# Expert stage of a two-layer decoder step: two buffers each for gathered rows and for results, with a VectorE copy ahead of the transposes

## The diff under test

`xg` and `ysb` become two buffers each, each with its own semaphore, and so do the one-column tables of row numbers. VectorE waits for a gather and copies the block to a fixed place (`rows_now`, over `wlru`), which the transposes then read; the copy for block n+2 stands between VectorE's second and third piece of work on block n. GpSimd issues four gathers at the start, then in each turn the gather of block n+4, once that buffer has been copied out, and the scatter of block n; it no longer waits for a gather to land before the next one. The loops of GpSimd, ScalarE and VectorE run in pairs of blocks, so a layer with an odd number of blocks has one empty block added, for which TensorE runs four one-column products.

```diff
-        slot_now = sb("slot_now", [P, 1], U32)
+        slot_now = [sb(f"slot_now{k}", [P, 1], U32) for k in range(2)]
         homes = sb("homes", [P, TABLE], U32)
-        home_now = sb("home_now", [P, 1], U32)
+        home_now = [sb(f"home_now{k}", [P, 1], U32) for k in range(2)]
...
-        xg = cut(ra, 0, 512)
-        ysb = cut(rb, 512, 512)
+        xg = [cut(ra, 0, 512), cut(rf, 4096, 512)]
+        ysb = [cut(rb, 512, 512), cut(rf, 4608, 512)]
+        rows_now = wlru[:, :]
...
+        gathered = [sem(f"gathered{k}") for k in range(2)]
+        y_stored = [sem(f"y_stored{k}") for k in range(2)]
...
+        def block_counts(eng):
+
+            even = eng.value_load(blocks[0:1, 66:67], min_val=0, max_val=DEPTH * (MAXBLK + 1))
+            pairs = (eng.value_load(blocks[0:1, 65:66], min_val=EXPERTS, max_val=MAXBLK) + 1) >> 1
+            return even, pairs
...
                 def reload_slot(g, s):
-                    over = sp.value_load(blocks[0:1, bass.ds(g * RING + (66 + s - RING + 1), 1)],
-                                         min_val=1, max_val=DEPTH * MAXBLK)
-                    sp.wait_ge(S["down_done"], over)
+                    over = sp.value_load(blocks[0:1, bass.ds(g * RING + (33 + s - RING + 1), 1)],
+                                         min_val=1, max_val=MAXBLK)
+                    sp.wait_ge(S["down_done"], over + done_before + L)
                     load_gate_up(g * RING + s, s)
                     load_down(g * RING + s, s)
 
@@ -554,13 +566,18 @@
                         reload_slot(g, s)
                 for s in range(EXPERTS % RING):
                     reload_slot(EXPERTS // RING, s)
-                total = sp.value_load(blocks[0:1, 98:99], min_val=1, max_val=DEPTH * MAXBLK)
-                sp.wait_ge(S["y_stored"], total * 16)
+                even, pairs = block_counts(sp)
+                here = sp.value_load(blocks[0:1, 65:66], min_val=EXPERTS, max_val=MAXBLK)
+                sp.wait_ge(y_stored[0], ((even >> 1) + pairs) * 16)
+                sp.wait_ge(y_stored[1], ((even >> 1) + (here >> 1)) * 16)
...
+                sp.wait_ge(S["xt_ready"], even + pairs * 2 + L + 1)
+                for k in range(2):
+                    sp.wait_ge(y_stored[k], ((even >> 1) + pairs) * 16)
+                    sp.wait_ge(gathered[k], ((even >> 1) + pairs + 2 * (L + 1)) * 16)
...
-                def hold():
-
-                    nc.gpsimd.tensor_tensor(sm[0:1, 211:212], cst[0:1, 0:1], cst[0:1, 0:1], ALU.mult) \
-                        .then_inc(S["held"], 1)
-
-                def scatter_rows(block, n):
-                    pool.wait_ge(S["y_ready"], n + L + 1)
-                    nc.gpsimd.tensor_tensor(sm[0:1, 212:213], cst[0:1, 0:1], cst[0:1, 0:1], ALU.mult)
-                    nc.gpsimd.tensor_copy(home_now[:, :], homes[:, block]).then_inc(S["home_copied"], 1)
-                    pool.wait_ge(S["home_copied"], n)
-                    nc.gpsimd.tensor_tensor(sm[0:1, 213:214], cst[0:1, 0:1], cst[0:1, 0:1], ALU.mult)
+                def pause(cell):
+
+                    nc.gpsimd.tensor_tensor(sm[0:1, cell:cell + 1], cst[0:1, 0:1], cst[0:1, 0:1], ALU.mult)
+
+                def next_slots(k, block):
+                    nc.gpsimd.tensor_copy(slot_now[k][:, :], slots[:, block]).then_inc(S["slot_copied"], 1)
+
+                def gather_rows(k):
                     nc.gpsimd.indirect_dma_start(
-                        y_halves, bass.IndirectOffsetOnAxis(ap=home_now[:, 0:1], axis=0), ysb, None,
+                        xg[k], None, h_halves, bass.IndirectOffsetOnAxis(ap=slot_now[k][:, 0:1], axis=0),
+                        bounds_check=2 * T - 1, oob_is_err=False) \
+                        .then_inc(gathered[k], 16)
+
+                def scatter_rows(k):
+                    nc.gpsimd.indirect_dma_start(
+                        y_halves, bass.IndirectOffsetOnAxis(ap=home_now[k][:, 0:1], axis=0), ysb[k], None,
                         bounds_check=4 * T - 1, oob_is_err=False) \
-                        .then_inc(S["y_stored"], 16)
-
-                def gather(block):
-                    nc.gpsimd.tensor_copy(slot_now[:, :], slots[:, block]).then_inc(S["slot_copied"], 1)
-
-                def gather_rows(n):
-                    pool.wait_ge(S["slot_copied"], n)
-                    hold()
-                    nc.gpsimd.indirect_dma_start(
-                        xg, None, h_halves, bass.IndirectOffsetOnAxis(ap=slot_now[:, 0:1], axis=0),
-                        bounds_check=2 * T - 1, oob_is_err=False) \
-                        .then_inc(S["gathered"], 16)
+                        .then_inc(y_stored[k], 16)
 
                 pool.wait_ge(S["table_ready"], L + 1)
-                gather(slice(0, 1))
-                before = pool.value_load(blocks[0:1, 66:67], min_val=0, max_val=DEPTH * MAXBLK)
-                if L > 0:
-                    pool.wait_ge(S["held"], before + 2 * L)
-                gather_rows(before + L + 1)
-                here = pool.value_load(blocks[0:1, 65:66], min_val=EXPERTS, max_val=MAXBLK)
-
-                def next_rows(n):
-                    pool.wait_ge(S["xg_used"], before + n + L + 1)
-                    pool.wait_ge(S["gathered"], (before + n + L + 1) * 16)
-                    pool.wait_ge(S["held"], before + n + 2 * L + 1)
-                    nc.gpsimd.tensor_tensor(sm[0:1, 212:213], cst[0:1, 0:1], cst[0:1, 0:1], ALU.mult)
-                    gather(bass.ds(n + 1, 1))
-                    gather_rows(before + n + L + 2)
-
-                next_rows(0)
-                with pool.Fori(1, here) as n:
-                    next_rows(n)
-                    scatter_rows(bass.ds(n - 1, 1), before + n)
-                total = pool.value_load(blocks[0:1, 98:99], min_val=1, max_val=DEPTH * MAXBLK)
-                scatter_rows(bass.ds(here - 1, 1), total)
-                pool.wait_ge(S["gathered"], (total + L + 1) * 16)
-                pool.wait_ge(S["held"], total + 2 * L + 1)
-                hold()
+                even, pairs = block_counts(pool)
+                for n in range(4):
+                    if n >= 2:
+                        pool.wait_ge(S["staged"], even + 2 * L + n - 1)
+                        pause(211)
+                    next_slots(n % 2, slice(n, n + 1))
+                    pool.wait_ge(S["slot_copied"], even + 4 * L + n + 1)
+                    pause(212)
+                    gather_rows(n % 2)
+                with pool.Fori(0, pairs) as p:
+                    for k in range(2):
+                        n = p * 2 + k
+                        pool.wait_ge(S["staged"], even + n + 2 * L + 3)
+                        pause(211)
+                        next_slots(k, bass.ds(n + 4, 1))
+                        pool.wait_ge(S["slot_copied"], even + n + 4 * L + 5)
+                        pause(212)
+                        gather_rows(k)
+                        pool.wait_ge(S["y_ready"], even + n + L + 2)
+                        pause(213)
+                        nc.gpsimd.tensor_copy(home_now[k][:, :], homes[:, bass.ds(n, 1)]) \
+                            .then_inc(S["home_copied"], 1)
+                        pool.wait_ge(S["home_copied"], even + n + 1)
+                        pause(214)
+                        scatter_rows(k)
+                for k in range(2):
+                    pool.wait_ge(gathered[k], ((even >> 1) + pairs + 2 * (L + 1)) * 16)
+                    pause(215 + k)
+                for k in range(2):
+                    pool.wait_ge(y_stored[k], ((even >> 1) + pairs) * 16)
+                    pause(217 + k)
...
-                    act.wait_ge(S["xg_used"], n)
+                    act.wait_ge(S["rows_turned"], n)
                     copy(xT, bank[0][:, :].rearrange("p (k h n) -> p k h n", k=4, h=2)).then_inc(S["xt_ready"], 1)
...
-                here = act.value_load(blocks[0:1, 65:66], min_val=EXPERTS, max_val=MAXBLK)
-                with act.Fori(0, here) as n:
-                    act.wait_ge(S["gu_done"], before + n + 1)
+                even, pairs = block_counts(act)
+                with act.Fori(0, pairs * 2) as n:
+                    act.wait_ge(S["gu_done"], done_before + n + L + 1)
                     fn(act1, bank[2][:, 0:P], ACT.Silu).then_inc(S["silu_done"], 1)
-                    rows_transposed(before + n + L + 2)
+                    rows_transposed(done_before + n + 2 * L + 2)
...
+                link(V.tensor_tensor(sm[:, 191:192], sm[:, 191:192], r_tab[:, 65:66], ALU.add))
+                link(V.tensor_scalar(r_pairs, iota[:, 0:32], 2.0, r_tab[:, 65:66], ALU.mult, ALU.is_lt))
+                link(V.tensor_reduce(sm[:, 192:193], r_pairs, AX_X, ALU.add))
+                link(V.scalar_tensor_tensor(sm[:, 190:191], sm[:, 192:193], 2.0, sm[:, 190:191], ALU.mult, ALU.add))
...
-                before = dve.value_load(blocks[0:1, 66:67], min_val=0, max_val=DEPTH * MAXBLK)
```

(105 more changed lines are left out.)

## The computation

```python
g_sel = jnp.argmax(g_logits, axis=-1)
...
top_v, top_i = lax.top_k(e_in, TOP_K)                      # TOP_K = 2, N_EXPERTS = 32, D_EXPERT = 256
w_sel = jax.nn.softmax(top_v, axis=-1) * g_prob[rows, g_sel][:, None]
idx = g_sel[:, None] * EXPERTS_PER_GROUP + top_i
gates = jnp.einsum('tk,tke->te', w_sel, jax.nn.one_hot(idx, N_EXPERTS, dtype=F32))
hg = jnp.einsum('td,edf->tef', t, lw['w_gate'])            # t: 576 tokens x 1024
hu = jnp.einsum('td,edf->tef', t, lw['w_up'])
a = jax.nn.silu(hg) * hu * gates[:, :, None].astype(hg.dtype)
y = jnp.einsum('tef,efd->td', a, lw['w_down'])
```

## The kernel as it stood

| | before |
|---|---|
| time, median of 3 (lowest to highest) | 1561.19 us (1554.81 to 1566.04) |
| span of the profiled execution | 1551.0 us |
| PE busy | 1248.0 us (80%) |
| DVE busy | 542.4 us (35%) |
| ACT busy | 359.1 us (23%) |
| POOL busy | 320.4 us (21%) |
| mean granted TensorE clock | 0.916 |
| chain that ended last | PE 56%, DMA 20%, DVE 9%, issue 6%, ACT 5% |
| of it, DMA `ra<-h_rows,slot_now` (the gather) | 19% |

### Profiler output for the unedited kernel

How to read it: one execution, slowest core, us unless ns; L and a number is a source line. 1 busy time by engine, 2 the same in 40 slices (tenths; PEclk the granted TensorE clock), 3 DMA queues, 4 the chain that set the end, 5 groups by cost and what they waited for, 6 DMA issues and landing times.

```text
span 1551.0 us, 22262 instructions
## 1 busy us (share of the span) xinstructions
PE 1248.0 (80%) x7203; PEld 755.2 (49%) x7204; DVE 542.4 (35%) x1345; ACT 359.1 (23%) x819; POOL 320.4 (21%) x729
## 2 busy tenths in 40 slices
PE   5999987779947887887499998787997578788881
PEld 4777644444443443444277765445446344344440
DVE  2275685321361111111526647642223411111115
ACT  4133323450201111111314323335211001111112
POOL 0011520000003333333102043100000133333430
PEclk9999999799958999999699999979995699999996
DMA  6310032231476889995532002331129499978835
GB/s 219 103 37 28 12 106 77 63 122 51 160 314 259 325 347 402 407 407 234 189 120 65 28 0 70 90 95 55 68 112 360 150 407 407 390 295 326 314 150 189
DMA packets 105047, 292.85 MB, mean 189 GB/s; under 512 B 15278, under 2 KB 36110, under 8 KB 104594
## 3 DMA queue, kind: packets, MB, share of 16 engines
q1 hardware_dynamic: 91570, 266.93, 46.4%
q0 software_dynamic: 13408, 25.04, 4.5%
HBM read 283.67 MB, written 27.09 MB: 200 GB/s over the span
## 4 chain that ended last, share of the span: by engine, by line
PE 56%; DMA 20%; DVE 9%; issue 6%; ACT 5%; POOL 2%; POOLq 1%; SPq 0%; DVEq 0%; ACTq 0%
DMA ra<-h_rows,slot_now 19%; PE bank L1550 14%; PE bank L1829 9%; PE bank L1900 5%; PE bank L1911 3%; PE bank L1882 3%; PE bank L1760 2%; PE bank L1582 2%; PE bank L1855 2%; PE bank L1676 1%; PE bank L1672 1%; PE bank L1782 1%; PE bank L1743 1%; PE bank L1645 1%; DVE x L1492 1%
## 5 line engine op out<-in xcount | busy, mean ns | idle before, releaser
L1550 PE MATMUL bank<-ra,rb 128*128 128x288 f32 (+1 forms) x896 | 222.5, 411 | 1.9 <-ACT ra L739 1.9
L1550 PEld LDWEIGHTS bank<-ra,rb 128*128 128x128 f32 (+1 forms) x896 | 169.1, 190 | 52.5 <-issue 3.4
L1485 DVE COPY rb<-bank 128x512 f32<-128x512 f32 x71 | 49.1, 692 | 234.3 <-DMA y_rows<-rb,home_now 178.6
L989 ACT ACTIVATE rb<-bank 128x128 f32<-128x128 f32 x71 | 19.7, 277 | 416.7 <-PE bank L1900 416.7
L1882 PE MATMUL bank<-cst,ra 128*128 128x128 f32 x292 | 48.8, 291 | 72.9 <-DMA ra<-h_rows,slot_now 72.9
L1900 PE MATMUL bank<-rg,rb 128*64 128x256 f32 x768 | 92.7, 396 | 8.1 <-issue 5.7
L1911 PE MATMUL bank<-re,rb 128*64 128x512 f32 x296 | 76.3, 639 | 14.2 <-DVE rb L1481 14.2
L1900 PE MATMUL bank<-re,rb 128*64 128x256 f32 x736 | 84.9, 384 | 2.6 <-issue 1.0
L700 POOL DMA_INDIRECT ra<-h_rows,slot_now x73 | 77.0, 1055 | 39.7 <-issue 39.7
L1479 DVE TENSOR_TENSOR rb<-rb,bank 128x128 f32<-128x128 f32 x71 | 20.5, 288 | 184.1 <-ACT rb L989 184.1
L1900 PEld LDWEIGHTS bank<-rg,rb 128*64 128x64 f32 x768 | 57.0, 143 | 53.5 <-issue 29.7
(11 more groups left out here) (357 smaller groups left out, 2021.9 us busy)
## 6 DMA issues: line engine op xcount, KB each, us to landing
rg<-in_w_moe SPq DMA_DIRECT2D x24, 2048.0 KB, 11.4
re<-in_w_moe SPq DMA_DIRECT2D x20, 2048.0 KB, 13.7
re<-in_w_moe SPq DMA_DIRECT2D x30, 1024.0 KB, 15.8
rg<-in_w_moe SPq DMA_DIRECT2D x24, 1024.0 KB, 13.9
rf<-in_w_moe SPq DMA_DIRECT2D x10, 2048.0 KB, 13.6
ra<-in_w_moe SPq DMA_DIRECT2D x10, 2048.0 KB, 14.0
rb<-in_win SPq DMA_DIRECT2D x28, 512.0 KB, 3.9
rb<-in_w_moe SPq DMA_DIRECT2D x10, 1024.0 KB, 13.3
```

Of the source, the lines that this page charges most:

```text
L1485: V.tensor_copy(ysb, bank[5][:, :]).then_inc(S["y_ready"], 1)
L1550: ins = mm(bk[:mrows, 0:HALF], win[:, n % 4, k, :mrows], hT[:, k, cols], start=k == 0, stop=k == KT - 1)
```

## On the chip

Change in run time: -2.9%.

| | before | after |
|---|---|---|
| time, median (lowest to highest) | 1560.33 us (1554.81 to 1566.04) | 1518.84 us (1514.42 to 1524.77) |
| ratio after / before | | 0.971, 95% interval 0.967 to 0.976 |
| the same, in five further rounds | 1566.5 us | 1511.5 us, ratio 0.968 (0.962 to 0.974) |
| span of the profiled execution | 1551.0 us | 1512.2 us |
| TensorE idle before the transposes of gathered rows | 72.9 us | 15.4 us |

The ratios are the recorded estimates with their intervals. The plain quotients of the medians beside them are 0.973 and 0.965.

The account below looks back on a forecast made before the run. The prediction took TensorE's wait for gathered rows, with one landing buffer, to bound the expert stage: 57 us won less about 5 added, so 1561 - 52 = 1509 us, between 1488 and 1534, with the weight stream as possible cap.

Parts of the forecast that it names:

- The wait for gathered rows: Expert stage: TensorE lost 72.9 us before the transposes, all to the gather; the second gather buffer takes this wait away.
- Its worth, 57 us: Expert stage: what removing TensorE's wait for gathered rows should win, 73 - 16 = 57 us.
- 49 places: Expert stage: the forecast's 49 TensorE waits for gathered rows, each with about 0.3 us that is not won.
- 16 for activation work that they hid: Expert stage: the part of the 73 us of waits not won, as the waits hid activation work.
- its 0.3 us: Expert stage: the part of each of 49 waits not won; wait shown 1.13 us, blocks 8.01 against 7.14 us.
- Split over the layers: Expert stages: some 28 us won in the first layer, some 25 us in the second.
- Weight stream as a cap: Expert stage: at 407 GB/s an expert and its rows need 8.4 us; DMA and TensorE about level ending first layer.
- Added work: Both layers: copy ahead of first block two or three us a layer, opening gathers, last waits, empty block; about 5 us.
- The second result buffer: Expert stage, VectorE: takes its wait for the scatter off its queue; no separate size given.
- The staging copy: Expert stage: one added VectorE copy of 128x512 per block, said to fit beside the 1.94 us of down products.
- The way to the other side: Expert stage: gathers landing in over 14 us make each block wait, 18 us more, 1579 us; slower given 0.03.

## Review

### Why the prediction was right, point by point

The main cause: under the full weight stream a gather and a scatter each took 6 us to land. With one buffer for each, two loops had to close once a block: GpSimd, gather and TensorE's transposes in 8.15 us, and GpSimd, scatter and VectorE's result copy in 7.9 us, where TensorE's own chain of work needs 7.14 us. Two buffers of each kind take both loops out. The two expert stages (from the first gate product to the last down product) fell from 569.0 to 514.4 us, by 54.6, and the time from 1560.33 to 1518.84 us (forecast: 1509 us, 1488 to 1534).

- **The wait for gathered rows: the right mechanism.** It fell from 72.9 us to the 15.4 us ahead of the layers' first blocks, and a wait in a row is not its worth: a block with 1.13 us of it was only 0.87 us longer than one without.
- **Its worth, 57 us: near the measured 54.6, in part by luck.** The forecast took 73 us of waits in 49 places less 16 for activation work that they hid. (49 times its 0.3 us is 14.7, not 16.) But two of the 49, 13.6 us, stand ahead of the layers' first blocks, where a second buffer does nothing: the changed kernel waits 15.4 us there. That leaves 59.3 us in 47 waits, worth about 47 us by the forecast's own 0.26 us of hidden work each, an estimate. In the other direction the forecast left out TensorE's clock: behind six of the waits the kernel before ran its down products at 3.2 to 3.6 us in place of 1.94, at a granted clock of 0.56 in the one looked at, 8.8 us in all, and the changed kernel never did. The two nearly cancel. No run parts the clock from the waits.
- **Split over the layers: right in the same way.** Forecast some 28 and 25 us, measured 28.8 and 25.9.
- **Weight stream as a cap, about level at the end of the first layer: right, and it costs next to nothing.** TensorE waited for weights once there, 0.90 us at the last expert, and with half the weight bytes (and one buffer of each kind) the first stage was no more than 0.7 us shorter. The weights' landing time rose (2 MB into `rg`: 11.8 to 16.0 us in the first layer), which the ring of six places took up.
- **Added work: about right.** Forecast 5 us. It was 3.9 us between routing and the first products and 0.4 us at the tail. The copy of each block, 0.43 us, hid beside the down products.
- **The second result buffer: its part was missed.** The forecast gave all 57 us to the gather buffer and said of the other only that it takes a wait off VectorE's queue. With the full change but one result buffer the kernel took 1549.46 us and its stages 546.1 us; with the full change but one gather buffer it took 1545.76 us and its stages 545.5 us. Each buffer taken back costs 31 to 32 us, and what is left is worth only about 23, where both are worth 54.6: when one loop is gone, the other holds the block, at 7.9 or 7.8 us. The rows before showed it: VectorE waited 178.6 us for scatters, and its result copies followed each other every 7.9 us. The 57 us could be won only because the change removes both.
- **The staging copy has a part of its own, which the forecast counted only as work.** With one gather buffer the gather's loop is 7.80 us and not 8.15, because VectorE's copy empties the buffer sooner than the transposes did. So the 23 us of that kernel are not the second result buffer's alone; how they divide stays open.
- **The way to the other side, landings over 14 us: did not happen.** They stayed at 6.2 us, with two gathers in flight.
- **The 10 us between forecast and the first measurement** are for the most part not in the stages. The first pair of profiles differs by 11.5 us in the mixers, which run the same instructions; the same kernel's mixers spread by 5 to 8 us between profiles, with the granted clock. In five further rounds the ratio was 0.968, which is 50 us of 1560.

That the stream makes the landings slow is shown: the kernel before with half the weight bytes had gathers landing in 3.3 us and a first stage of 246.8 us, as short as the changed kernel's 247.6, with one buffer of each kind.

### What to carry to other kernels

When a wait on a single buffer is to be removed, first leave out of its row the waits that no buffer removes, as here the 13.6 us ahead of the first blocks. Then list every loop that passes through a single buffer and write its length beside the engine's own chain: here 8.15 (gather), 7.9 (scatter), 7.14 (TensorE). Removing only the longest gives the step to the next, not to the chain: about 23 us here, and not 54.6. And the latency in such a loop is set by what else the DMA engines carry: measure it under the full stream, and count a second buffer and a lighter stream as two cures for the same wait.

### What the runs showed of the hardware

- A row gather's landing time roughly doubles with the load of the DMA engines: 3.3 us at 224 GB/s, 6.1 us near 407 GB/s; scatters 4.8 and 6.0 us. A second gather in flight does not lengthen it (6.2 us).
- Identical mixers differed by 12.5 us in length (447.0 and 459.5 us for the first), with a granted clock of 0.88 and 0.75 in the stretch from 210 to 320 us. That is over a quarter of this change's gain, so a gain read from one pair of profiles should be summed over the stage that was changed and not over the span.
